# Summing eight squared tiles on TensorE instead of VectorE ahead of an RMS statistic

### What is the reference?

```python
def rms_norm(x, g):
    xf = x.astype(jnp.float32)
    y = xf * lax.rsqrt(jnp.mean(xf * xf, axis=-1, keepdims=True) + EPS)
    return (y * g.astype(jnp.float32)).astype(x.dtype)
...
    u = rms_norm(h, norm_mix_g[l])
    proj = jnp.einsum('bsd,de->bse', u, w_in[l])          # 1024 -> 2304 columns
    y_conv = gate_b * causal_dwconv(gate_c * hc, conv_w[l])
    ...                                                    # windowed attention gives y_attn
    y = jnp.concatenate([rms_norm(y_conv, out_norm_conv_g[l]),
                         rms_norm(y_attn, out_norm_attn_g[l])], axis=-1)
    h = h + jnp.einsum('bse,ed->bsd', y, w_out[l])
    ...                                                    # gated MLP, 1024 -> 2 x 2816 -> 1024
```

### What was edited?

TensorE no longer waits for a sum of squares. It multiplies each of the eight squared tiles by the mean matrix as that tile's square arrives, and PSUM accumulates them. VectorE's seven additions are gone. For the later statistic, ScalarE copies the mean out of PSUM into square_sum behind the root, and the constant that multiplies it there is EPS / 128 in place of EPS / 1024, since every partition now holds the mean and not one part of a sum.

```diff
--- before.py
+++ after.py
@@ -328,7 +328,7 @@
         table_loaded, zeros_set = sem("table_loaded"), sem("zeros_set")
         first_half_hi_done, first_half_split = sem("first_half_hi_done"), sem("first_half_split")
         eps_set, mean_set, consts_set = sem("eps_set"), sem("mean_set"), sem("consts_set")
-        x_squared, x_square_added = sem("x_squared"), sem("x_square_added")
+        x_squared = sem("x_squared")
         x_hi_done, x_split = sem("x_hi_done"), sem("x_split")
         stat_done, stat_read, rstd_ready = sem("stat_done"), sem("stat_read"), sem("rstd_ready")
         table_ready, rows_done, rows_copied = sem("table_ready"), sem("rows_done"), sem("rows_copied")
@@ -478,7 +478,7 @@
             pool.memset(mean_model[:, :], 1.0 / D_MODEL).then_inc(mean_set, 1)
             pool.memset(halo_table, 0.0).then_inc(table_zeroed, 1)
             pool.memset(mean_branch[:, :], 1.0 / CONV_WIDTH)
-            pool.memset(mean_eps[:, :], EPS / D_MODEL).then_inc(consts_set, 1)
+            pool.memset(mean_eps[:, :], EPS / P).then_inc(consts_set, 1)
             pool.memset(v32[:, :, 1:3, :], 0.0)
             pool.memset(vh32[:, :, 1:3, :], 0.0).then_inc(zeros_set, 1)
             for u in range(UNITS):
@@ -675,8 +675,11 @@
                     project(n // 2, n % 2)
                 elif name == "mix_stat":
                     pe.wait_ge(consts_set, 1)
-                    pe.wait_ge(x_square_added, KD - 1)
-                    statistic(ST_MIX, mean_model[:, :], square_sum[:, :], TX)
+                    for k in range(KD):
+                        pe.wait_ge(x_squared, k + 1)
+                        mm = pe.matmul(psum[:, STAT_BANK, 0:TX], mean_model[:, :], x_square[:, k, :],
+                                       start=k == 0, stop=k == KD - 1)
+                    mm.then_inc(stat_done, 1)
                 elif name == "bias":
                     make_bias()
                 elif name == "head_stat":
@@ -855,6 +858,7 @@
                     weight_hi(n)
                 elif name == "mix_root":
                     root(ST_MIX, rstd[:, :], TX, eps)
+                    act.activation(square_sum[:, :], psum[:, STAT_BANK, 0:TX], ACT.Copy)
                 elif name == "set_sinks":
                     act.wait_ge(vec_loaded, 16)
                     act.wait_ge(gains_ready, 1)
@@ -952,17 +956,6 @@
                 dve.scalar_tensor_tensor(u_lo[:, k, :], x_in[:, k, :], x_gains[:, k:k + 1], u_hi[:, k, :].bitcast(F32),
                                          ALU.mult, ALU.subtract).then_inc(x_split, 1)
 
-            def add_x_square(k):
-
-                dve.wait_ge(x_squared, k + 1)
-                if k == 1:
-                    dve.tensor_tensor(square_sum[:, :], x_square[:, 0, :], x_square[:, 1, :], ALU.add) \
-                       .then_inc(x_square_added, 1)
-                elif k >= 2:
-                    dve.wait_ge(x_square_added, k - 1)
-                    dve.tensor_tensor(square_sum[:, :], square_sum[:, :], x_square[:, k, :], ALU.add) \
-                       .then_inc(x_square_added, 1)
-
             def evacuate(s):
                 dve.wait_ge(unit_done, s + 1)
                 bank = psum[:, BANK_OF["tile", s], :]
@@ -1152,8 +1145,6 @@
                     dve.wait_ge(rows_done, 1)
                     dve.tensor_copy(halo_bias[:, :, :], psum[:, PT_BANKS[1], 0:2 * HALO_KEYS]
                                     .rearrange("p (e k) -> p e k", e=2)).then_inc(halo_bias_copied, 1)
-            for k in range(KD):
-                add_x_square(k)
             dve.wait_ge(vec_loaded, 16)
             dve.tensor_scalar(q_gain[:, :], column(V_Q_G), HEAD_DIM ** -0.5, None, ALU.mult)
             dve.tensor_scalar(neg_sinks[:, :], vec[:, V_SINKS:V_SINKS + N_HEADS + 2], -1.0, None, ALU.mult) \
```

### Where does the old version spend its time?

The page is one execution under the profiler, slowest core; times in us unless marked ns, Lnnn a source line. Parts: engine busy times, 40 slices in busy tenths (PEclk is TensorE's granted clock), DMA queues, the critical chain, the costliest instruction groups (busy, mean ns, idle before and its releaser), DMA issues.

```text
span 311.8 us, 5959 instructions; the slowest of 8 cores (309.3 to 311.8 us)
## 1 busy us (share of the span) xinstructions
PE 300.6 (96%) x2373; PEld 293.8 (94%) x2373; DVE 238.5 (76%) x438; ACT 179.3 (58%) x319; POOL 67.8 (22%) x50
## 2 busy tenths in 40 slices
PE   7759999999998999999999999999999999999996
PEld 6758999998998999999999999999999999999996
DVE  0875678878797986799999999999999995444410
ACT  2886768656366664966676566567566643333310
POOL 2000000000000000375564664664654000000000
PEclk9586999999999999999999999999999999999999
DMA  6994951234354375266555555565466468777400
GB/s 161 290 290 110 244 163 67 69 135 137 128 192 154 118 222 191 80 203 204 196 158 196 194 168 189 186 192 177 174 200 182 135 193 257 205 205 207 141 19 17
DMA packets 16695, 52.61 MB, mean 169 GB/s; under 512 B 1779, under 2 KB 4124, under 8 KB 16668
## 3 DMA queue, kind: packets, MB, share of 16 engines
q1 hardware_dynamic: 16624, 52.18, 54.0%
q10 hardware_dynamic: 44, 0.05, 0.1%
HBM read 51.16 MB, written 1.06 MB: 168 GB/s over the span
## 4 chain that ended last, share of the span: by engine, by line
PE 88%; DVE 4%; DMA 4%; ACT 1%; SPq 1%; issue 0%; DVEq 0%
PE psum L493 27%; PE psum L495 27%; PE psum L494 27%; DMA w_raw<-w_main 4%; PE psum L622 2%; PE psum L508 1%; PE psum L580 1%; PE psum L601 1%; DVE w_lo L397 1%; ACT scratch L734 1%; SPq L448 1%; DVE square_sum L963 1%; DVE scratch L1005 1%; DVE g_lo L1009 0%; ACT w_hi L723 0%
## 5 line engine op out<-in xcount | busy, mean ns | idle before, releaser
L493 PE MATMUL psum<-u_hi,w_hi 128*128 128x258 f32 (+2 forms) x496 | 146.9, 296 | 2.9 <-DVE u_lo L952 2.8
L495 PE MATMUL psum<-u_hi,w_lo 128*128 128x258 f32 (+2 forms) x496 | 142.8, 288 | 0.0
L494 PE MATMUL psum<-u_lo,w_hi 128*128 128x258 f32 (+2 forms) x496 | 142.4, 287 | 0.0
L718 ACT ACTIVATE w_hi<-w_raw 128x1024 fp32r<-128x1024 f32 (+1 forms) x91 | 93.8, 1034 | 33.6 <-PE psum L495 32.4
L397 POOL TENSOR_TENSOR w_lo<-w_raw,w_hi 128x512 fp32r<-128x512 f32 x40 | 66.1, 1673 | 170.2 <-ACT w_hi L718 170.2
L397 DVE TENSOR_TENSOR w_lo<-w_raw,w_hi 128x1024 fp32r<-128x1024 f32 (+1 forms) x71 | 84.1, 1188 | 20.8 <-ACT w_hi L718 20.7
L493 PEld LDWEIGHTS psum<-u_hi,w_hi 128*128 128x128 f32 x496 | 95.3, 192 | 4.6 <-issue 3.6
L494 PEld LDWEIGHTS psum<-u_lo,w_hi 128*128 128x128 f32 x496 | 95.8, 193 | 0.7 <-issue 0.3
L495 PEld LDWEIGHTS psum<-u_hi,w_lo 128*128 128x128 f32 x496 | 95.3, 192 | 0.0
L493 PE MATMUL psum<-g_hi,w_hi 128*128 128x256 f32 (+1 forms) x240 | 67.5, 281 | 0.0
L495 PE MATMUL psum<-g_hi,w_lo 128*128 128x256 f32 (+1 forms) x240 | 67.2, 280 | 0.0
(11 more groups left out here) (120 smaller groups left out, 204.7 us busy)
## 6 DMA issues: line engine op xcount, KB each, us to landing
w_raw<-w_main SPq DMA_DIRECT2D x70, 512.0 KB, 4.3
w_raw<-w_down SPq DMA_DIRECT2D x16, 448.0 KB, 4.5
w_raw<-w_down SPq DMA_DIRECT2D x8, 512.0 KB, 4.4
x_gains<-x SPq DMA_DIRECT2D x3, 386.0 KB, 10.0
bias<-bias_rows SPq DMA_DIRECT2D x2, 512.0 KB, 8.2
out<-h SPq DMA_DIRECT2D x8, 128.0 KB, 4.3
x_gains<-x SPq DMA_DIRECT2D x1, 390.0 KB, 7.0
fix<-fixed SPq DMA_DIRECT2D x1, 128.0 KB, 7.0
```

The source lines that it names most:

```text
L493: pe.matmul(o, hi, a_hi, start=first, stop=False)
L494: pe.matmul(o, hi, a_lo, start=False, stop=False)
L495: return pe.matmul(o, lo, a_hi, start=False, stop=last)
L718: act.activation(w_hi[:, u % SLOTS, 0:n], w_raw[:, u % RAW_SLOTS, 0:n], ACT.Copy).then_inc(w_hi_done, 1)
```

### What were the times without the change?

| | |
|---|---|
| median of 3 runs | 313.25 us (313.15 to 313.91) |
| profiled execution | 313.68 us, span of its slowest core 311.8 us |
| spans of the 8 cores | 309.3, 311.4, 310.3, 309.4, 311.6, 309.6, 311.5, 311.8 us |
| busy share: TensorE, VectorE, ScalarE, GpSimd | 96%, 76%, 58%, 22% |
| chain of waits: TensorE, VectorE, DMA, ScalarE | 88%, 4%, 4%, 1% |
| of that chain, square_sum on VectorE (L963) and the squares on ScalarE (L734) | 1% each |
| granted TensorE clock in the first eight slices of 7.8 us, in tenths | 9 5 8 6 9 9 9 9 |

### What happened to the run time?

The kernel needs nearly the same time, 0.46% less.

The changed kernel takes 311.92 us (median of 4 runs, 311.46 to 312.32), beside 313.36 us for the kernel before in the same session (median of 4, 313.15 to 313.91). The ratio is 0.9954, with a 95% interval of 0.9942 to 0.9967: faster by 0.46%, or 1.4 us.

The account below looks back on a forecast made before the run. TensorE was taken to bound the kernel, with 88% of the chain of waits. Core 7 coming 1.8 us earlier, to a span of about 310.0 us, gave 311.5 us, range 310.8 to 312.8.

Parts of the forecast that it names:

- the clock of TensorE: Idle TensorE also costs clock: 0.51 from 22.9 to 28.8 us, a 258-column matmul step 0.21 us, against 0.12 to 0.13 us.
- The eight float32 matmuls: Statistic of x on TensorE: 8 x 0.65 = 5.2 us, about 19.2 to 24.4 us, squares ahead, root starting when it did.
- Where the gain was expected: After the statistic, tile 2's 24 matmuls take about 2.9 us, not 24.52 to 29.1 us; core 7 comes 1.8 us earlier.
- Cores that would gain nothing: Cores with an early statistic gain nothing; core 0's would finish near 24.0 us, not 22.4, ending about where it did.
- The extra copy: ScalarE's added copy falls into its idle time before the first head square.
- tile 3's weights: Tile 3's weights, split behind the root, are still ready in time by a few tenths of a us.
- The size: The slowest core moves by about 1.5 to 2 us, core 7's span to about 310.0 us; forecast time 311.5 us.
- The strongest way to be wrong: Clock falls to half during the eight float32 matmuls: they take 13 us, time about 319 us; 0.08 chance of slower overall.

### Why was the prediction right, and where 0.4 us of it went?

**The main cause is the clock of TensorE, not the work saved on VectorE.** Before the change TensorE stood idle for 2.7 to 4.6 us ahead of the statistic of x, and worked on at half clock for some microseconds. On core 7, the slowest, the granted clock was 0.51 of full from 22.9 to 28.8 us; after the change it is 1.00 in that stretch on every core. What shows that this is the cause: with the idle time filled by 15 matmuls of constants, and VectorE's additions and the single statistic left as they were, the kernel takes 310.83 us instead of 313.23 us, and the stretch from the start of the statistic to the next one on core 7 shrinks from 6.23 us (22.90 to 29.13) to 3.53 us (22.93 to 26.46). That is 2.70 us of clock. With the idle time put back into the changed kernel behind its statistic, for 3.02 us, the next projection (tile 2) takes 4.49 us instead of 3.19 us and the time rises to 316.48 us, 1.2 us above the 315.3 us that were forecast at most for a wait that costs only its own length. A page of the Trainium skill, "TensorE: Matmul & The Clock Gate", section "Terms", puts the penalty of a throttled stretch at about its length times (1 - K/N), where the clock passes K of every N pulses. By that rule the 5.9 us at a granted clock of 0.51 give an estimate of 2.9 us, and the measured 2.70 us agrees to 0.2 us.

**The eight float32 matmuls: right.** The prediction put the eight statistic matmuls on TensorE at 0.65 us each, 5.2 us, with the squares always ahead of them and the root starting when it did. On the slowest core after, the chain of waits gives them 5.19 us, tile 2 begins 4.90 us after their start, and no idle time stands before them; the root starts at 24.26 us, beside 24.56 us on core 7 before.

**Where the gain was expected: right.** The prediction said that the statistic would end no earlier and that tile 2 would speed up, from about 4.6 us to 2.9 us. Tile 2 takes 3.19 us from its first start to that of the head statistic. On core 7 before, 10.0 us passed from the start of the last projection matmul (19.13 us) to the first head statistic (29.13 us); after, it is 8.2 us on the slowest core (18.74 to 26.95 us). The difference is the 1.8 us that was forecast. It is less than the 2.70 us of clock because the accumulating statistic holds TensorE for 4.90 us. On core 7, waiting for VectorE's sum (22.90 us) and then multiplying once at full clock (a step of 0.35 us in the kernel with constant matmuls) would have taken it 4.00 us from the end of its projections, 0.9 us less. The times of the whole kernels fit that: the one with constant matmuls in the wait took 310.83 us, 0.8 us less than the changed kernel with VectorE's additions put back (311.65 us) in the same session.

**Cores that would gain nothing: right for core 0, wrong for the other early ones.** The prediction said that cores with an early statistic would stay where they were, and worked it out for core 0 (statistic at 21.53 us, span 309.3 us). There the clock dip was short, from 22.5 to 25.7 us. Core 0 was through with its projections by about 18.7 us and had its head statistic at 26.64 us; a core of the changed kernel that begins its statistic at that time (core 3, at 18.68 us) has it at 26.77 us, with a span of 309.5 us. But cores 3 and 5 also had an early statistic before (21.57 and 21.95 us), because their projections were over by about 17.2 us, and they stood idle for 4.24 and 4.59 us. In the changed kernel core 4 begins its statistic at 17.22 us and has its head statistic at 25.30 us, where those two had theirs at 26.73 and 26.91 us. So an estimate from these rows is that they gain 1.4 to 1.6 us. The slip cost nothing in the forecast time, since neither of them was the slowest core.

**The extra copy and tile 3's weights: right.** The copy of the mean on ScalarE takes 0.47 us and leaves 0.32 us of idle time behind it. The prediction had tile 3's weights ready in time by a few tenths. Their low part is ready at 27.20 us (25.98 and 1.22). The record of tile 3's first matmul starts at 27.30 us, behind the head statistic, with no idle time before it, and in the chain of waits its work begins at 27.76 us. So between 0.1 and 0.56 us were to spare: right, but narrowly. VectorE's relief was given no share in the sum, rightly: with its seven additions put back, the changed kernel takes 311.65 us, and 311.92 us without them, the same within the noise.

**The size: the step from the profiled execution to the median was mis-sized.** The prediction took 1.8 us off the median of 313.25 us and came to 311.5 us; measured is 311.92 us, within the range. But the 1.8 us were worked out for core 7 of one profiled execution, which took 313.68 us, 0.4 us above that median. Its own forecast span of 310.0 us, with the 1.9 us that lie between span and time in both profiled executions, gives 311.9 us. The medians moved by 1.4 us (313.36 to 311.92). That the longest dip was shorter in other executions of the kernel before is likely and not shown, as they have no trace: in the ten that were timed beside the experiments the slowest core's span was 310.3 to 311.8 us, and its mean granted clock was 0.978 in eight of them and 0.983 and 0.988 in the two quickest. The two profiled executions lie 2.2 us apart (313.68 and 311.46 us), which flatters the change by 0.4 us: the slowest core began its statistic at 18.86 us after, while core 7 before was through with its projections only by about 19.25 us.

**The strongest way to be wrong did not happen.** The clock could have dropped to half during the eight float32 matmuls and brought about 319 us. They ran from 16.9 to 24.2 us on the various cores, and the granted clock was 1.00 on all of them from 16 to 40 us.

### What carries over to other kernels?

When the engine that sets the end waits a few microseconds for a short side computation, price the clock behind the wait as well as the wait: here 2.7 us of clock stood behind 3.5 us of idle time, and the busy share did not show it, since TensorE counts as busy at half clock (5.90 of 5.90 us at a granted clock of 0.51). Here moving the reduction onto TensorE paid by keeping that engine busy, and not by the work it took from VectorE: eight statistic matmuls took 4.90 us, and with constant matmuls that filled the wait, and one statistic behind them, the kernel was 0.8 us faster still. When a change acts differently on each core, work out the slowest core of an execution and add the offset from span to time; don't subtract one execution's gain from the median of others.

### What did the runs show of the hardware?

The clock can fall after TensorE has gone back to work, and not only in the idle time. With the idle time put back, core 1 shows 1.00 in the 3 us of idle time and in the first microsecond of tile 2, and then 0.53 from 28.7 to 32.3 us with TensorE busy throughout. The same stands in the trace of the kernel before on core 2. Its windows, with the length, busy time and count of PE, PEld, DVE, ACT and POOL, then PEclk, DMA share and GB/s:

```profile
19.40:22.40 3.00, 0.00 (x0) 0.00 (x0) 2.58 (x7) 2.65 (x4) 0.00 (x0) 1.00 1.00 302
22.40:23.80 1.40, 1.33 (x8) 1.09 (x9) 0.06 (x1) 0.41 (x1) 0.00 (x0) 1.00 1.02 206
23.80:28.00 4.20, 4.20 (x24) 4.07 (x22) 3.36 (x5) 3.43 (x6) 0.00 (x0) 0.59 0.15 40
```

On core 7 of that kernel, by contrast, it fell while TensorE still waited: 1.00 from 19.4 to 21.8 us and 0.50 from 21.9 to 22.9 us. So a matmul that runs slowly can be paying for a wait that ended before it.

The Trainium skill, "TensorE: Matmul & The Clock Gate", section "What's actually happening", says that "the default state is throttled, and activity releases the throttle". The trace agrees: with the idle time put back, core 1 worked without a break from 28.7 to 32.3 us at about half clock (1.2 of 2.4 GHz), and from 32.3 us on the clock was 1.00.

The length of the dip does not follow that of the idle time. In the kernel before, core 0 was idle for 2.66 us, and its clock was 0.50 from 22.5 to 25.7 us; core 7 was idle for 3.48 us and had 0.51 from 22.9 to 28.8 us. Core 5 was idle for longer than either, 4.59 us, and its clock rose again at about 24.8 us:

```profile
17.09 0.28 PE L495 MATMUL psum<-u_hi,w_lo 128*128 128x258 f32 x1
21.95 1.62 PE L508 MATMUL psum<-square_sum,mean_model 128*128 128x386 f32 x2 [4.59 <-DVE square_sum L963]
```

```profile
22.00:24.60 2.60, 2.60 (x8) 1.99 (x9) 0.00 (x0) 0.95 (x2) 0.00 (x0) 0.50 0.79 152
24.70:28.00 3.30, 3.30 (x24) 3.03 (x24) 3.14 (x5) 2.60 (x5) 0.00 (x0) 0.98 0.15 25
```

A shorter wait passed without a dip: with the constant matmuls, core 5 was idle for 1.46 us ahead of them (18.16 to 19.62 us), and its clock was 1.00 from 17 to 26 us.
